# A hybrid decoder layer in fp32: 35 of 76 projection units as seven products of quarters, with a weight ring of three slots around them

## The chip, the cores and the metric

The kernel runs on one core of a Trainium2 chip. The metric is the device time of one execution, in microseconds (us). Everything is fp32. In the profile TensorE is PE (its weight loads are PEld), VectorE is DVE, ScalarE is ACT, GpSimd is POOL, and SyncE, whose queue issues the weight transfers, is SP.

## The reference, cut to what matters

```python
h = _rmsnorm(x, norm_mix_g) * (1 + sc1) + sh1                # x: 256 prompt rows and 8*4 sample rows, 2048 wide
z, xbc, dt_raw, glu_in, gate_ssd, gate_conf = _split(h @ w_in, IN_SPLITS)
...                                                          # depthwise conv and SSD scan over xbc -> y
ssd_branch = y.reshape(bsz, t, SSD_INNER) @ w_ssd_out
u = u_a * jax.nn.sigmoid(u_g)
v, cconv_new = _causal_dwconv(u, cconv0, conf_conv_w, conf_conv_b)
v = jax.nn.silu(_layernorm(v, conf_ln_g, conf_ln_b))
conf_branch = v @ w_conf_out
mixed = (jax.nn.sigmoid(gate_ssd) * ssd_branch + jax.nn.sigmoid(gate_conf) * conf_branch) @ w_o
x = x + g1 * mixed
h2 = _rmsnorm(x, norm_ffn_g) * (1 + sc2) + sh2
x = x + g2 * _hier_moe(h2, ...)                              # 32 experts, top 2
```

sh1 to g2 are six vectors per sequence, silu(c) @ w_ada + b_ada.

## The kernel before, in words

All 288 tokens are handled together, channels on the partitions. A projection is cut into **units** of 256 output columns (2 MB of weights, [128, 16, 256] in SBUF). Such a unit is two chunks of 128 columns; each chunk is 16 matmuls of a 128x128 weight tile on 288 token columns, summed in one PSUM bank. The profile counts an fp32 matmul as two records, so a unit has 64. The chunks of the units take banks 0 to 3 in turn.

Weights come through a **ring** of four slots of 2 MB. SP issues every transfer in program order; before each it waits until PE has finished the unit that had the slot (a wait on the bank's semaphore, or on `ada_used`). The phases stand in the list `PHASES`: a letter is a unit, "p" and "c" are projection units, "a" is one eighth of a 2048-wide segment of w_ada (2 MB too, but 16 matmuls of 9 columns of weights against 512; it is short on PE). In order: ada (16 a), glu (`WOVEN`, "ppca" eight times), z1 ("papapapa"), co (w_conf_out, "aaaapppppppp"), xbc (12 p), z2 (4 p), then the SSD stage with its 8 gate units gs inside, so (w_ssd_out, "aaaappappappapap"), wo (w_o, "paapaapaapaapppp"), and the MoE stage: 32 experts of 6 MB each, through the ring and two slots in `work`. A phase name with a number counts its p units from 0 here: wo 1 is the second p of wo. Experts' first transfers are issued within wo (`first_expert`, ahead of its ninth unit) and behind it.

Each engine has its own written order. DVE takes the finished banks (co: times the gate; xbc: copies and four conv taps; so: times gate, sum into `merged`; wo: residual, `x_mid`), ACT those of z1 and z2 (SiLU). Between the p units of wo PE also does the router's work: L1656 and L1661 before wo 1, L1669 before wo 2 (it waits for copies by ACT, L1124 and L1128, that follow ACT's work on the chunks of wo 1), and L1626 and L1642 (square sums and router logits of four chunks) before wo 3, 5 and 7. The logits wait for `xs_s`, a small multiply of the 32 sample columns of each chunk on POOL (L823). In the kernel before POOL has little else to do from the end of glu to the MoE stage.

## Time and profile before

| | us |
|---|---|
| three runs | 2097.65, 2104.06, 2116.82 |
| median | 2104.06 |
| the profiled execution, first to last instruction | 2100.8 |
| PE busy in it | 1912.3 (91%) |
| DVE, ACT, POOL busy | 739.8, 243.7, 272.6 |

The profiled execution is 3.3 us below the median; the runs spread by 19 us. No other time is given for it than its span. A row of the profile names the engine, the line of the program, what is written and read, and times in us from the first instruction.

### The profile page before, as it was taken

The page shows a single profiled execution, that of the slowest core. Times are in us where ns is not written, and L with a number is a line of the kernel's source. Part 1 is how long each engine was busy: PE and PEld are TensorE (multiplying, and loading weights), DVE is VectorE, ACT ScalarE, POOL GpSimd, SP SyncE. Part 2 cuts the span into 40 slices and gives each one's busy share as a digit, 9 for nine tenths or more (in the row PEclk, how much of TensorE's full clock was granted, in tenths as well). Part 3 has the DMA queues.
Part 4 walks back from the last instruction along what each step waited for, and adds up shares of the span by engine and source line. Part 5 has one row for each costly group of instructions (what it writes and reads, how often), then busy time and mean ns, then how long its engine had stood idle before and what let it go on. Part 6 is the DMA issues. An engine that isn't in the chain of part 4 may idle for free.

```text
span 2100.8 us, 32538 instructions
## 1 busy us (share of the span) xinstructions
PE 1912.3 (91%) x12849; PEld 1396.9 (66%) x12849; DVE 739.8 (35%) x1622; ACT 243.7 (12%) x591; POOL 272.6 (13%) x454
## 2 busy tenths in 40 slices
PE   7599999999989999999999999999989987777774
PEld 3177777776757777777776757776777765555552
DVE  3135756656120132331655641110033232222224
ACT  1010000002140000002222220011120100000002
POOL 1013341506000000000111110010001111111111
PEclk9799999999999999999999999999989999999997
DMA  9965754553684433426544475659539999999984
GB/s 380 394 232 181 279 191 162 168 188 137 245 280 140 146 121 120 150 90 186 150 122 148 148 236 176 221 215 366 190 125 422 423 422 423 423 420 409 403 354 176
DMA packets 243667, 512.57 MB, mean 244 GB/s; under 512 B 18048, under 2 KB 208700, under 8 KB 213684
## 3 DMA queue, kind: packets, MB, share of 16 engines
q1 hardware_dynamic: 232765, 494.75, 64.3%
q0 software_dynamic: 10784, 16.21, 2.2%
q8 instruction: 79, 1.29, 0.3%
q14 instruction: 39, 0.31, 0.0%
HBM read 498.70 MB, written 37.15 MB: 255 GB/s over the span
## 4 chain that ended last, share of the span: by engine, by line
PE 76%; DMA 19%; DVE 2%; ACT 1%; issue 1%; POOL 0%; DVEq 0%; SPq 0%; POOLq 0%; ACTq 0%
PE bank L1324 45%; DMA ring<-in_w_exp_down 13%; PE bank L1559 6%; PE bank L1332 6%; PE bank L1843 4%; PE bank L1866 3%; PE bank L1343 3%; DMA ring<-in_w_ada 3%; PE bank L1545 1%; PE bank L1574 1%; PE bank L1591 1%; PE bank L1392 1%; PE bank L1828 1%; PE bank L1552 1%; DMA ring<-in_w_conf_out 1%
## 5 line engine op out<-in xcount | busy, mean ns | idle before, releaser
L1324 PE MATMUL bank<-hT,ring 128*128 128x288 f32 x2304 | 566.1, 408 | 3.1 <-DVE hT L2038 3.1
L1324 PEld LDWEIGHTS bank<-hT,ring 128*128 128x128 f32 x2304 | 439.4, 191 | 132.0 <-issue 11.0
L1324 PE MATMUL bank<-work,ring 128*128 128x288 f32 x1536 | 379.3, 409 | 5.6 <-DMA ring<-in_w_conf_out 4.1
L1324 PEld LDWEIGHTS bank<-work,ring 128*128 128x128 f32 x1536 | 292.7, 191 | 93.8 <-issue 5.2
L1866 PE MATMUL bank<-ring,work 128*64 128x512 f32 x512 | 116.9, 598 | 31.6 <-DMA ring<-in_w_exp_down 28.6
L1843 PE MATMUL bank<-ring,work 128*64 128x128 f32 x2048 | 120.3, 276 | 27.1 <-DMA ring<-in_w_exp_gate 14.1
L1843 PE MATMUL bank<-work 128*64 128x128 f32 x2048 | 120.2, 277 | 25.1 <-DMA work<-in_w_exp_up 12.7
L1843 PEld LDWEIGHTS bank<-ring,work 128*64 128x64 f32 x2048 | 114.0, 138 | 40.1 <-issue 25.3
L1843 PEld LDWEIGHTS bank<-work 128*64 128x64 f32 x2048 | 114.4, 139 | 37.6 <-issue 21.2
L2099 DVE SCALAR_TENSOR_TENSOR rs<-work,vcol,rs 128x256 f32<-128x256 f32 x232 | 133.4, 575 | 0.0
L1559 PE MATMUL bank<-hT,ring 128*128 128x288 f32 x512 | 130.0, 413 | 0.0
L2099 DVE SCALAR_TENSOR_TENSOR stat<-work,vcol,stat 128x256 f32<-128x256 f32 x232 | 128.1, 552 | 0.0
L1343 PE MATMUL bank<-ring,work 128*9 128x512 f32 x768 | 99.6, 645 | 30.2 <-DMA ring<-in_w_ada 26.7
L1332 PE MATMUL bank<-hT,ring 128*128 128x288 f32 x512 | 125.5, 406 | 0.0
L1559 PEld LDWEIGHTS bank<-hT,ring 128*128 128x128 f32 x512 | 97.0, 192 | 32.4 <-ACT work L1083 3.9
L1332 PEld LDWEIGHTS bank<-hT,ring 128*128 128x128 f32 x512 | 97.3, 190 | 26.9
L2518 DVE TENSOR_TENSOR work<-bank,work 128x128 f32<-128x128 f32 x32 | 9.3, 292 | 262.1 <-PE bank L1843 262.1
L1866 PEld LDWEIGHTS bank<-ring,work 128*64 128x64 f32 x512 | 35.2, 136 | 92.7 <-issue 90.7
L851 POOL DMA_INDIRECT y_rows<-work,meta_i x30 | 30.4, 1012 | 402.6 <-DVE work L2512 387.7
L1343 PEld LDWEIGHTS bank<-ring,work 128*9 128x9 f32 x768 | 19.3, 94 | 91.2 <-issue 53.0
L2510 DVE SCALAR_TENSOR_TENSOR hT<-bank,work,hT 128x512 f32<-128x512 f32 x60 | 45.1, 751 | 72.7 <-PE bank L1866 68.0
L740 POOL TENSOR_TENSOR work<-work 128x128 f32<-128x128 f32 x124 | 63.8, 514 | 9.7
(428 smaller groups left out, 1415.6 us busy)
## 6 DMA issues: line engine op xcount, KB each, us to landing
ring<-in_w_in SPq DMA_DIRECT2D x52, 2048.0 KB, 8.2
ring<-in_w_ada SPq DMA_DIRECT2D x48, 2048.0 KB, 11.9
ring<-in_w_exp_down SPq DMA_DIRECT2D x32, 2048.0 KB, 28.2
work<-in_w_exp_gate SPq DMA_DIRECT2D x16, 2048.0 KB, 27.7
work<-in_w_exp_up SPq DMA_DIRECT2D x16, 2048.0 KB, 28.1
ring<-in_w_exp_gate SPq DMA_DIRECT2D x16, 2048.0 KB, 27.7
ring<-in_w_exp_up SPq DMA_DIRECT2D x16, 2048.0 KB, 28.2
ring<-in_w_conf_out SPq DMA_DIRECT2D x8, 2048.0 KB, 9.9
```

Of the source, the lines that this page charges most:

```text
L740: pool.link(gp, gp.tensor_tensor(acc_s, acc_s, tmp_s, ALU.add))
L851: gp.indirect_dma_start(out=y_rows, out_offset=bass.IndirectOffsetOnAxis(meta_i[:, 1, e:e + 1], 0), in_=yev[:, e % 2], in_offset=None, bou ...
L1324: mm = nc.tensor.matmul(bank[b][:, 0:T], ring[:, s, kk, j * P:(j + 1) * P], rhs[:, kk], start=(kk == 0), stop=(kk == KC - 1))
L1332: mm = nc.tensor.matmul(bank[b][:, 0:T], ring[:, s, kk, j * P:(j + 1) * P], rhs[:, kk], start=(kk == 0), stop=(kk == KC - 1))
L1343: mm = nc.tensor.matmul(bank[b][32 * q:32 * q + NSEQ], cT[:, kk], ada_slot(s)[:, row, 512 * q:512 * (q + 1)], start=(kk == 0), stop=(kk == ...
L1392: mm = nc.tensor.transpose(bank[b][:, t0:t0 + rows], xrow[0:rows, q, c * P:(c + 1) * P], ident[0:rows, 0:rows])
L1545: mm = nc.tensor.transpose(bank[b][:, n * P:(n + 1) * P], s0[:, par, 4 * b + n], ident[:])
L1559: mm = nc.tensor.matmul(bank[4][:, 0:T], ring[:, 2 * gg + k // 2, kk, par * P:(par + 1) * P], hT[:, kk], start=(kk == 0), stop=(kk == KC - 1))
L1843: mm = nc.tensor.matmul(bank[b][WIN * f:WIN * (f + 1), 0:P], hw[:, p, h0:h0 + WIN], eslot(s)[:, UC * kk + P * f:UC * kk + P * f + P], star ...
L1866: mm = nc.tensor.matmul(bank[6 + n][WIN * dh:WIN * (dh + 1)], hid[:, p, WIN * f:WIN * (f + 1)], eslot(s)[:, c0:c0 + 512], start=(f == 0), ...
L2099: ins = ve.scalar_tensor_tensor(out=out, in0=u, scalar=tap, in1=cacc[j][:, 0:NP], op0=ALU.mult, op1=ALU.add)
L2510: math.link(ve, ve.scalar_tensor_tensor(out=atmp, in0=bank[6 + n][:], scalar=column(gate_p, e), in1=g2h[:, half], op0=ALU.mult, op1=ALU.mult))
```

## The change: what it does

**Seven products.** In 35 units (co 1 to 7, xbc 1 to 11, z2 0 to 3, so 1 to 7, wo 1 to 6) the weights W (2048x256) and the activations X (2048x288) are cut into quarters, 1024 rows by 128 and by 144 columns. The 2x2 product of quarters is made with seven products (Winograd's form of Strassen's method) in place of eight; `seven()` on PE issues 7 times 8 matmuls of 128x128 weights on 144 columns. POOL makes the weight sums of each unit (`weight_sums`: three to a scratch area, one in place) and, once for co, xbc, so and wo, the four sums of the activation quarters (`rhs_sums`; z2 uses those of xbc). Products that two results need are copied out of the bank by ACT while the bank goes on accumulating (`hold`), and DVE adds them at the end (`join`); only then does the old reader of the bank go on.

**Ring of three.** The scratch of the sums and of the held products is ring slot 3. So co, xbc, z2, so and wo use slots 0 to 2 alone; ada, glu, z1 and gs keep four. `PLAN` says which unit has which slot, and who had it before: in wo every p from wo 0 to wo 4 has slot 1. The experts' first slots change to match.

**Saved x.** The sums for xbc lie in xT, so x is written to DRAM (2.4 MB) at the start of glu and read back at the start of the SSD stage. The loops over chunks in co, xbc, so and wo are written out, and several semaphores are shared; that changes no work.

The core of the diff (the reading and writing of x, `released`, and the rewritten loops are left out):

```diff
+SHORT = ("co", "xbc", "z2", "so", "wo")
+SEVEN = [("co", n) for n in range(1, 8)] + [("xbc", n) for n in range(1, 12)] + [("z2", n) for n in range(4)]
+SEVEN += [("so", n) for n in range(1, 8)] + [("wo", n) for n in range(1, 7)]
+ORDER = {unit: f for f, unit in enumerate(SEVEN)}
+    plan, held, at = {}, {}, 0
+    for name, units in PHASES:
+        if name == "gs" or name not in SHORT:
+            at = 0
+        for u in range(len(units)):
+            s = at % (RING - 1 if name in SHORT else RING)
+            plan[name, u] = (s, len(held.setdefault(s, [])), held[s][-1] if held[s] else None)
+            held[s].append((name, u))
+            at += 1
+        if name == "gs":
+            at = 0
+    return plan, {s: len(h) for s, h in held.items()}, {s: h[-1] for s, h in held.items()}
...
-        SLOT_OF = [(4, 5, 0), (1, 2, 3)]
+        SLOT_OF = [(4, 5, 2), (0, 1, 3)]
...
+            def rhs_sums(name, src):
+                (b11, b12), (b21, b22) = [[src[:, HK * r:HK * (r + 1), HT * q:HT * (q + 1)] for q in range(2)] for r in range(2)]
+                t1, t2, t3, t4 = RHS[name]
+                for dst, x_, y_ in ((t1, b12, b11), (t2, b22, t1[0][1]), (t4, b21, t2[0][1]), (t3, b22, b12)):
+                    for k0, d_ in dst:
+                        k = slice(k0, k0 + d_.shape[1])
+                        pool.link(gp, gp.tensor_tensor(d_, x_[:, k], y_[:, k], ALU.subtract))
...
+            def weight_sums(name, n, between=None):
+                f, u = ORDER[name, n], [v for v, kind in enumerate(UNITS[name]) if kind == "p"][n]
+                s, r, _ = PLAN[name, u]
+                (a11, a21), (a12, a22) = [[ring[:, s, HK * r_:HK * (r_ + 1), P * q:P * (q + 1)] for q in range(2)] for r_ in range(2)]
+                s1, s2, s4 = wsum
+                gp.wait_ge(slot_loaded[s], 16 * (r + 1))
+                if f:
+                    gp.wait_ge(S["wsum_used"], 2 * f - 1)
+                gp.tensor_tensor(s1, a21, a22, ALU.add).then_inc(S["wsum_ready"], 1)
+                if f:
+                    gp.wait_ge(S["wsum_used"], 2 * f)
+                gp.wait_ge(S["wsum_ready"], 4 * f + 1)
+                gp.tensor_tensor(s2, s1, a11, ALU.subtract).then_inc(S["wsum_ready"], 1)
+                if between:
+                    between()
+                if f:
+                    last, m = SEVEN[f - 1]
+                    b, k = banks_of(m)[0]
...
+            def scaled_samples(c):
                 gp.wait_ge(S["x_mid"], c + 1)
                 gp.tensor_tensor(bl(hT[:, c:c + 1, NP:T]), bl(xT[:, c:c + 1, NP:T]), bc(scaleA[:, c:c + 1, 1:NSEQ], NL),
                                  ALU.mult).then_inc(S["xs_s"], 1)
+            for c in range(KC):
+                if c % 2 == 0 and ("wo", c // 2 + 2) in ORDER:
+                    weight_sums("wo", c // 2 + 2, lambda: [scaled_samples(c), scaled_samples(c + 1)])
+                elif ("wo", c // 2 + 2) not in ORDER:
+                    scaled_samples(c)
...
+            def hold(name, n, between=None):
+                f = ORDER[name, n]
+                (a_, _), (b_, _) = banks_of(n)
+                if f >= 2:
+                    ac.wait_ge(S["joined"], f - 1)
+                ac.wait_ge(S["wsum_used"], 2 * f + 1)
+                ac.activation(held_p[f % 2][:, 0:T], bank[a_][:, 0:T], ACT.Copy).then_inc(S["held"], 1)
+                if between:
+                    between()
+                ac.wait_ge(S["wsum_used"], 2 * f + 2)
+                ac.activation(held_p[f % 2][:, T:T + HT], bank[b_][:, HT:T], ACT.Copy).then_inc(S["held"], 1)
             def square(src, dst, of_quarter=None, done=0):
...
+                fill(name, a_, ka)
+                product(bank[a_], 0, quarter(0, 0), part(0, 0), first=True)
+                pe.wait_ge(S["rsum_ready"], rsum)
+                pe.wait_ge(S["wsum_ready"], 4 * f + 1)
+                product(bank[a_], 1, summed(0), right_sum(0)).then_inc(S["wsum_used"], 1)
+                fill(name, b_, kb)
+                product(bank[b_], 0, quarter(1, 1), right_sum(3), first=True)
+                pe.wait_ge(S["wsum_ready"], 4 * f + 2)
+                product(bank[b_], 1, summed(1), right_sum(1)).then_inc(S["wsum_used"], 1)
+                pe.wait_ge(S["held"], 2 * f + 1)
+                product(bank[a_], 0, quarter(1, 0), part(1, 0))
+                pe.wait_ge(S["wsum_ready"], 4 * f + 3)
+                product(bank[a_], 1, summed(2), part(1, 1), last=True).then_inc(bank_ready[a_], 1)
+                pe.wait_ge(S["held"], 2 * f + 2)
+                pe.wait_ge(S["wsum_ready"], 4 * f + 4)
+                product(bank[b_], 1, quarter(0, 1), right_sum(2), last=True).then_inc(bank_ready[b_], 1)
...
+            def join(name, n):
+                f = ORDER[name, n]
+                (a_, ka), (b_, kb) = banks_of(n)
+                p1, p5, p6 = [held_p[f % 2][:, HT * j:HT * (j + 1)] for j in range(3)]
+                lo, hi = slice(0, HT), slice(HT, T)
+                ve.wait_ge(S["held"], 2 * f + 2)
+                dve.link(ve, ve.tensor_tensor(p6, p6, p1, ALU.add))
+                take(name, a_, ka)
+                dve.mark(ve.tensor_tensor(bank[a_][:, hi], bank[a_][:, hi], p6, ALU.add))
+                take(name, b_, kb)
+                dve.link(ve, ve.tensor_tensor(p1, bank[b_][:, hi], p1, ALU.add))
+                dve.mark(ve.tensor_tensor(bank[b_][:, lo], bank[b_][:, lo], p1, ALU.add))
+                dve.link(ve, ve.tensor_tensor(bank[b_][:, hi], p1, p5, ALU.add))
+                ve.sem_inc(S["joined"], 1)
```

**PE, the unit co 1** (banks 2 and 3). Before:

```order
L1303 MATMUL bank5<-ident,work 128x128 [waits bank_free5,part_ready]
L1303 MATMUL bank5<-ident,work 128x128 x3
L1324 MATMUL bank2<-work,ring 128x288 [waits bank_free2,slot_loaded1]
L1324 MATMUL bank2<-work,ring 128x288 x15
L1324 MATMUL bank3<-work,ring 128x288 [waits bank_free3]
L1324 MATMUL bank3<-work,ring 128x288 x15
```

Now (the seventh product, of bank3, follows and waits for `wsum_ready` and `held`):

```order
L1480 MATMUL bank2<-work,ring 128x144 [waits bank_free2,slot_loaded1]
L1480 MATMUL bank2<-work,ring 128x144 x7
L1480 MATMUL bank2<-work,ring 128x144 [waits wsum_ready,rsum_ready]
L1480 MATMUL bank2<-work,ring 128x144 x7
L1480 MATMUL bank3<-work,ring 128x144 [waits bank_free3]
L1480 MATMUL bank3<-work,ring 128x144 x7
L1480 MATMUL bank3<-work,ring 128x144 [waits wsum_ready]
L1480 MATMUL bank3<-work,ring 128x144 x7
L1480 MATMUL bank2<-work,ring 128x144 [waits held]
L1480 MATMUL bank2<-work,ring 128x144 x7
L1480 MATMUL bank2<-work,ring 128x144 [waits wsum_ready]
L1480 MATMUL bank2<-work,ring 128x144 x7
```

Two sums of 16 matmuls have become seven of 8; four of them wait for POOL's sums and two for ACT's copies.

**SP in wo**, from the load of wo 0 (the first `in_w_o`) to that of wo 3. Before:

```order
L485 DMA ring<-in_w_o 128x16x256 [waits ada_used]
L475 DMA ring<-in_w_ada 128x2x2048 [waits bank_ready1]
L475 DMA ring<-in_w_ada 128x2x2048 [waits ada_used]
L485 DMA ring<-in_w_o 128x16x256 [waits bank_ready3]
L475 DMA ring<-in_w_ada 128x2x2048 [waits bank_ready1]
L475 DMA ring<-in_w_ada 128x2x2048 [waits ada_used]
L485 DMA ring<-in_w_o 128x16x256 [waits ada_used]
L475 DMA ring<-in_w_ada 128x2x2048 [waits bank_ready3]
L600 DMA work<-in_w_exp_gate 128x4096 [waits merged]
L600 DMA work<-in_w_exp_up 128x4096
L475 DMA ring<-in_w_ada 128x2x2048 [waits ada_used]
L485 DMA ring<-in_w_o 128x16x256 [waits ada_used]
```

Now:

```order
L537 DMA ring<-in_w_o 128x16x256 [waits bank_ready1]
L526 DMA ring<-in_w_ada 128x2x2048 [waits ada_used]
L526 DMA ring<-in_w_ada 128x2x2048 [waits bank_ready3]
L537 DMA ring<-in_w_o 128x16x256 [waits bank_ready1]
L526 DMA ring<-in_w_ada 128x2x2048 [waits ada_used] x2
L537 DMA ring<-in_w_o 128x16x256 [waits bank_ready3]
L526 DMA ring<-in_w_ada 128x2x2048 [waits ada_used]
L626 DMA work<-in_w_exp_gate 128x4096 [waits merged]
L626 DMA work<-in_w_exp_up 128x4096
L526 DMA ring<-in_w_ada 128x2x2048 [waits ada_used]
L537 DMA ring<-in_w_o 128x16x256 [waits bank_ready1]
```

The transfers stand in the same order. Before, the load of wo 1 (the second `in_w_o`) waited for so's last unit and that of wo 2 for a unit a; now each load of a p unit waits for the bank of the p unit just before it (bank_ready1, then 3, then 1).

**POOL in wo**, the end of its set-up and the sample columns (hT<-xT,scaleA). Before:

```order
L817 MEMSET work 64x1 [waits pool_step]
L816 MEMSET work 64x1 [waits pool_step]
L817 MEMSET work 64x1 [waits pool_step]
L823 TENSOR_TENSOR hT<-xT,scaleA 128x32 [waits pool_step,x_mid,scale_ready]
L823 TENSOR_TENSOR hT<-xT,scaleA 128x32 [waits x_mid] x9
L827 TENSOR_TENSOR work<-work,rbias 128x108 [waits rb_out]
L823 TENSOR_TENSOR hT<-xT,scaleA 128x32 [waits x_mid] x6
```

Now:

```order
L905 MEMSET work 64x1 [waits pool_step]
L816 TENSOR_TENSOR ring<-ring 128x1024 [waits pool_step,wsum_used,slot_loaded1,scale_ready]
L820 TENSOR_TENSOR ring<-ring 128x1024 [waits wsum_ready,wsum_used]
L912 TENSOR_TENSOR hT<-xT,scaleA 128x32 [waits x_mid] x2
L828 TENSOR_TENSOR ring<-ring 128x1024 [waits wsum_ready,bank_ready2]
L829 TENSOR_TENSOR ring<-ring 128x8x128
L816 TENSOR_TENSOR ring<-ring 128x1024 [waits wsum_used,slot_loaded1]
L820 TENSOR_TENSOR ring<-ring 128x1024 [waits wsum_ready,wsum_used]
L912 TENSOR_TENSOR hT<-xT,scaleA 128x32 [waits x_mid] x2
L828 TENSOR_TENSOR ring<-ring 128x1024 [waits wsum_ready,bank_ready0]
L829 TENSOR_TENSOR ring<-ring 128x8x128
```

The multiplies of chunks 2 and 3 (the second x2) now stand behind the first two sums of wo 3, the first of which waits for wo 3's weights to land (`slot_loaded1`).

## Rows read from the trace of the kernel before

**Rows 1.** The page: the span in 40 slices, PE and its clock
```profile
PE   7599999999989999999999999999989987777774
...
PEclk9799999999999999999999999999989999999997
```

**Rows 2.** The chain that ended last, in order of time (start us, us)
```profile
729.94 219.16 PE bank L1324 x896
...
1531.79 2.68 PE bank L1688 x24
```

**Rows 3.** Xbc and MoE windows: PE, PEld, DVE, ACT, POOL, clock, DMA share, GB/s
```profile
726.00:917.00 191.00, 191.00 (x815) 149.61 (x815) 58.09 (x175) 16.07 (x28) 0.00 (x0) 0.99 0.41 132
1720.00:2046.00 326.00, 247.95 (x3074) 183.66 (x3072) 93.67 (x143) 11.10 (x40) 39.53 (x39) 0.99 0.99 406
```

**Rows 4.** PE over time in the SSD stage (start us, us)
```profile
1210.79 0.38 PE L1565 MATMUL bank<-work 128*128 128x128 f32 x2
...
1211.24 0.39 PE L1567 MATMUL bank<-work 128*128 128x128 f32 x2
```

**Rows 5.** POOL and DVE lines, duration ns min/median/max
```profile
L780 POOL TENSOR_TENSOR work<-work,rs x16: 1895/1897/1898, 987.6 to 1216.7; 128x1024 f32<-128x1024 f32 x16
...
L2099 DVE SCALAR_TENSOR_TENSOR rs<-work,vcol,rs x232: 471/577/678, 143.9 to 516.3; 128x256 f32<-128x256 f32 x116
...
L2212 DVE SCALAR_TENSOR_TENSOR work<-work,vcol x72: 484/485/489, 741.1 to 920.5; 128x256 f32<-128x256 f32 x72
```

**Rows 6.** PE over time where co begins
```profile
579.56 1.90 PE L1343 MATMUL bank<-ring,work 128*9 128x512 f32 x16
...
599.29 17.48 PE L1324 MATMUL bank<-work,ring 128*128 128x288 f32 x64 [4.13 <-DMA ring<-in_w_conf_out]
```

**Rows 7.** SP over time in wo
```profile
1416.14 0.37 SPq L475 DMA_DIRECT2D ring<-in_w_ada  x1
...
1419.73 0.38 SPq L485 DMA_DIRECT2D ring<-in_w_o  x1
```

**Rows 8.** DMA issues of SP in three windows (last column: us to landing)
```profile
ring<-in_w_o SPq DMA_DIRECT2D x1, 2048.0 KB, 8.2
...
ring<-in_w_ada SPq DMA_DIRECT2D x1, 2048.0 KB, 7.3
...
ring<-in_w_o SPq DMA_DIRECT2D x1, 2048.0 KB, 25.7
```

**Rows 9.** PE where so begins
```profile
1232.44 3.35 PE L1343 MATMUL bank<-ring,work 128*9 128x512 f32 x16 [3.50 <-ACT work L1083]
...
1245.23 17.00 PE L1324 MATMUL bank<-work,ring 128*128 128x288 f32 x69 [0.53 <-DMA ring<-in_w_ssd_out]
```

**Rows 10.** PE in wo, from the end of its first unit
```profile
1394.88 3.62 PE L1343 MATMUL bank<-ring,work 128*9 128x512 f32 x32
...
1400.33 15.79 PE L1324 MATMUL bank<-work,ring 128*128 128x288 f32 x64
...
1422.67 0.60 PE L1669 MATMUL bank<-work 9*128 9x36 f32 x4 [3.00 <-ACT work L1128]
...
1423.47 17.30 PE L1324 MATMUL bank<-work,ring 128*128 128x288 f32 x64
...
1444.74 1.19 PE L1642 MATMUL bank<-hT,work 128*64 128x288 f32 x8
1445.86 15.79 PE L1324 MATMUL bank<-work,ring 128*128 128x288 f32 x64
1461.58 3.62 PE L1343 MATMUL bank<-ring,work 128*9 128x512 f32 x32
```

**Rows 11.** A window of PE in wo: PE busy, granted clock, DMA share, GB/s
```profile
1423.50:1425.50 2.00, 2.00 (x8) 0.50 0.99 426
```

**Rows 12.** DVE at the end of so
```profile
1377.95 0.45 DVE L2323 TENSOR_TENSOR work<-work,bank 128x288 f32 x1 [6.60 <-PE bank L1324]
1378.65 0.46 DVE L2325 TENSOR_TENSOR work<-work  x1 [0.25 <-DVE work L2323]
```

541 lines of the change are left out of this document (297 added, 244 removed).

## The prediction

> **What bounds the kernel now.** I read the page first: PE is busy in nine tenths or more of nearly every slice from the third to the twenty-ninth, with the granted clock in its highest tenth, and less in the last quarter [rows 1]. The chain of waits then says of what: in xbc and the first half of z2 it is one unbroken piece of the projection matmul, 896 records in 219.16 us, 0.2446 us a record, so a unit of 64 records costs 15.65 us [rows 2]. A matmul saved there is time saved. In the MoE stage the transfers are the bound, 406 GB/s at a DMA share of 0.99 while PE has gaps [rows 3]; it is not changed, and moves with the end of wo. So the sum is: PE time saved in the 35 units, less what the entries and exits of the phases cost with three slots and with a join behind a unit. Steady stretches and borders are separate questions, and the borders need the views of single waits.
>
> **The seven products.** A unit of the new kind has 7 x 8 matmuls, 112 records of 144 columns, where 64 of 288 stood. No row has 128x128 weights on 144 columns. The nearest, on 128 columns, are three products in the SSD stage, where four records take 0.45 us, 0.112 a record [rows 4], and 24 transposes in 2.68 us, 0.112 too, though the bank changes every eight records [rows 2]. So the weight load, one for each record, is hidden at 128 columns, and the change of bank is not seen. Between 0.112 at 128 and 0.2446 at 288 columns a straight line gives 0.1253 at 144, and a unit of 14.03 us. Bounds: at exactly half of a long record (0.1223) it is 13.7, a saving of 1.95; from above, if each of the seven groups with its waits cost 0.1 us beside, 14.7, a saving of 0.95. I take 14.03, next to measured rows: 1.62 saved, times 35 is **56.7 us**; the ends are 33 and 68.
>
> **POOL's sums** are four operations on 1024 columns a unit; that size took 1.90 us [rows 5], so 7.6 us of every 14. The first waits for product 2 of the unit before, the second for product 4, the third for product 6, each two products or more (2 us each) ahead of its use; POOL is free again before the next unit's turn. Nothing at steady state waits for it. `rhs_sums` (4 x 1152 columns, some 8.6 us by the same row) starts while an eight-form unit of 15.65 us runs, except for wo, where a unit, two a and the router's work lie ahead of its use. Cost 0, and if that cover went, 8.6 us for each of four phases. ACT's copies for `held` have two products (4 us) to hide in, and DVE's join lies beside the next unit, whose banks are the other two. Queued behind ACT's wait in `hold` is the SiLU of the unit before, and behind DVE's wait in `join` the reading of the banks; both are wanted a unit later. These cost 0 inside a phase; at its end they are in the open (below). Writing x in glu and reading it back lie beside PE-bound work: a 2 MB load alone lands in 8.2 us [rows 8], and glu has 15 us between loads. Cost 0, at most 8.
>
> **The entry of co.** Before, the first two a had been fetched early, and the first p started at 599.29 after a wait of 4.13 [rows 6]. By the plan a0 of co now takes the slot of z1's last p, which ends at 579.56 [rows 6], and a1 and a2 are issued behind it on the same queue. Five transfers must land before the first p: a load alone takes 7.3 [rows 8], and each behind it 5.5: a w_ada load issued at 1416.14 landed at 1423.4, the fourth one behind it at 1419.73 + 25.7 = 1445.4, 22.0 us for four [rows 7, 8]. So 579.6 + 7.3 + 4 x 5.5 = 608.9: **9.6 us** lost. Bounds: 0, if all goes as before, and 15.
>
> **The entry of so** has three units prefetched in place of four. The last a is issued when the first is used, 1232.44 + 3.35 = 1235.8, and lands 7.3 later; the first p lands 5.5 behind it, 1248.6, where it started at 1245.23 [rows 9]. With PE idle beforehand its clock falls: after 3.00 us idle, a unit of wo took 17.30 in place of 15.79, its first 2 us at a granted clock of 0.50, that is 1.2 GHz [rows 10, 11]. So 3.4 + 1.5 is **4.9 us**.
>
> **The ends of z2 and so.** Behind the last unit DVE now adds the held parts, four dependent steps of half a bank, and only then are its two chunks read. A full-bank step took 0.45 with 0.25 to the next [rows 12], so some 1.5 us for the join, and 1.2 for the one chunk more that waits at the end of so: **1.5 + 2.7 us**.
>
> **wo** is where three slots hurt. "paapaa": each p has slot 1, so its load is issued at the end of the p before it, and only two a, 3.6 us, lie between [rows 10]. Alone it lands in 8.2 [rows 8].
> - wo 1: 5.45 us from the end of wo 0 before (1394.88 to 1400.33) [rows 10]; now 8.2. Lost 2.7.
> - wo 2: ended by ACT's copies, 7.3 us behind wo 1's end [rows 7, 10]. They come behind the join and one chunk more: 9.8. Lost 2.5.
> - wo 3: count from wo 1's end. wo 2's load lands at 8.2, then come one a, two expert loads, one a and wo 3's load, at 5.5 each: 35.7. wo 2 itself ends at 9.8 + 14.0 + 1.5 = 25.3. The logits L1642 before wo 3 want POOL's multiplies of chunks 2 and 3, which now stand behind two weight sums of wo 3, which wait for its load: 3.8 us, and then the logits, 1.1 [rows 5, 10]. It starts at 35.7 + 5.3 = 41.0 with the short multiplies, 15.7 behind wo 2's end, before 5.1. Lost 10.6.
> - wo 4: 8.2 for 3.6. Lost 4.6.
> Then two loads are always ahead. Sum 20.4, and the fallen clock at wo 3 and 4, half of that at wo 1: 3.8. **24.2 us**; from 10 (loads overlapping better) to 32.
>
> **The sum**: 9.6 + 4.9 + 4.2 + 24.2 = 42.9 lost, 56.7 gained, 13.8 net. The profiled execution would go from 2100.8 to 2087; on the median of 2104.06, which lies 3.3 above it, **2090 us**.
>
> **The rivals.** (A) *The borders cost half*, because the transfers behind one another go faster or a neighbour's wait hides them: lost 21, net 35, 2069. For it: a wait before may cover part; against: [rows 7, 8] show what such a queue does in wo itself. (B) *Slower: the products do not follow one another without a gap.* A unit has ten semaphore waits where three stood; if each cost PE 0.14 us, a unit takes 15.4, 0.25 is saved, 9 in all, less 43: 34 slower, 2138. The deciding point is a unit of 14.4 us: above it the kernel is slower. Against it are the two rows at 0.112 [rows 2, 4], one of them with a change of bank; no row shows such a price, and none has this many waits. (C) *DVE and POOL get in each other's way in xbc.* For it: the same DVE form of 256 columns took 577 ns in glu, beside POOL's work, and 485 in xbc, where POOL did nothing [rows 3, 5]. DVE was busy 58.09 us of 191 there, 4.8 a unit [rows 3], and the join adds 2; with all of POOL's 7.6 laid end to end that is 14.4, just over the unit's 14.03, and the waits between them could make it 15: 11 units by 1 us, 2101. (D) *The change does not do what it says*, a wait in each unit keeping PE at the old 15.65: that is 43 slower, 2147; nothing in the order of the waits asks for it.
>
> On (C) the Trainium skill ("SBUF — State Buffer", Who interferes with whom) says that a DVE instruction with two SBUF inputs and a GpSimd one that reads SBUF cannot run at once: the later one blocks until the other ends. By that rule (C) would stand at its full price, 2101. The trace agrees as far as it goes, with the 577 against 485 ns.
>
> **How the numbers follow.** About 1%, 21 us, is what a measurement of this kernel can tell from no change. Forecast 0.50 (2090, its own range 2078 to 2103); A 0.20; B 0.14; C 0.10; D 0.06. A and a sixth of the forecast lie beyond -1%: faster 0.28. B and D, and nothing else, lie beyond +1%: slower 0.20. Same 0.52. The range reaches from A's far side to the near part of B: 2064 to 2128.
>
> **What would show it.** In the changed profile: a unit of the new kind in xbc at 14.0 us of PE without idle (over 14.4 refutes the gain); the first w_conf_out matmul 29 us behind the end of z1's last p; PE waiting on `in_w_o` before wo 1, 3 and 4, and before wo 3 the logits waiting on POOL; the MoE stage as long as before. I am wrong if PE shows waits on POOL or ACT within xbc, if experts' first transfers come too late and the MoE stage grows, or if the borders are half or double the 43.

## The result

The changed kernel takes **2100.4 us** (median, 2095.2 to 2105.6, 18 runs), the kernel before 2107.4 us (2097.65 to 2116.8, 18 runs) beside it: a ratio of 0.9968, 95% interval 0.9955 to 0.9981. It is 0.32% faster, 7 us, where 14 were forecast. Later runs were each compared with runs of the kernel before made with them; their ratios are used below.

The two profiled executions, 2100.8 and 2103.0 us from first to last instruction, differ by +2.2. A run's time is some 1.8 us longer than that length (2104.8 for 2103.0), so the execution of before lay about 4.8 us under its median and this one 4.4 over: 9 us of what follows is the difference between two runs. The page of after: the slices of PE and its granted clock [rows 1], and what each engine was busy.

```profile
PE 1871.5 (89%) x14529; PEld 1463.2 (70%) x14529; DVE 949.3 (45%) x1797; ACT 263.5 (13%) x659; POOL 646.2 (31%) x611
...
PE   7599999999979999989999989987989987777774
...
PEclk9899999999989999999989989998979999999997
```

PE's clock was 0.974 in the mean before and is 0.960: there are more places where it stops and comes back slowly. Where the time went is read from the starts of the same PE rows in both traces. Lengths in us, each from one row's start to the next one's, and what the forecast had put down for the difference. Two kernels of the experiments stand beside them.

| stretch of PE | before | after | difference | forecast | ring3 | final |
|---|---|---|---|---|---|---|
| start to co's first p | 599.3 | 611.3 | +12.0 | +9.6 | 610.8 | 597.8 |
| co | 127.8 | 116.2 | -11.6 | -11.3 | 127.5 | 117.5 |
| xbc, z2 to the tail's transposes | 221.9 | 200.7 | -21.2 | -21.1 | 223.4 | 198.4 |
| rest of z2, to SSD's first gate product | 39.0 | 45.2 | **+6.2** | **-1.7** | 38.4 | 37.2 |
| SSD and so's entry | 257.3 | 264.2 | +7.0 | +4.9 | 257.2 | 260.0 |
| so | 133.9 | 125.0 | -8.9 | -8.6 | 136.1 | 130.9 |
| wo | 152.6 | 167.2 | +14.6 | +14.5 | 168.3 | 135.7 |
| router | 29.7 | 34.1 | **+4.3** | **0** | 32.9 | 34.1 |
| experts to the end | 539.3 | 539.1 | -0.2 | 0 | 539.6 | 539.1 |

(Stretches end at the same rows' starts; wo ends with its last unit. In "final" two ada units, 3.6 us, have moved from wo to the end of so's row, and one, 1.8 us, from the first row to co's.) The rows of the changed kernel behind the entries, the products and wo, PE over time (start us, busy us; in brackets the idle time before it and what ended it), answering to [rows 2, 6, 9, 10]:

```profile
595.23 2.52 PE L1456 MATMUL bank<-ring,work 128*9 128x512 f32 x16 [3.84 <-DMA ring<-in_w_ada]
...
611.31 18.52 PE L1427 MATMUL bank<-work,ring 128*128 128x288 f32 x64 [4.13 <-DMA ring<-in_w_conf_out]
...
730.98 1.32 PE L1648 MATMUL bank<-ident,acum 128*32 128x128 f32 x12 [1.30 <-DVEq L2350]
732.23 17.80 PE L1427 MATMUL bank<-hT,ring 128*128 128x288 f32 x64
749.86 2.12 PE L1480 MATMUL bank<-hT,ring 128*128 128x144 f32 x16
...
937.11 1.91 PE L1661 MATMUL bank<-ident,work 128*27 128x128 f32 x8 [6.98 <-ACTq L1152]
938.81 3.26 PE L1480 MATMUL bank<-hT,ring 128*128 128x144 f32 x16
...
1237.63 17.68 PE L1427 MATMUL bank<-work,ring 128*128 128x288 f32 x64 [5.19 <-DMA ring<-in_w_ssd_out]
...
1362.63 15.79 PE L1427 MATMUL bank<-work,ring 128*128 128x288 f32 x64 [2.70 <-DVE work L2496]
1386.77 2.23 PE L1480 MATMUL bank<-work,ring 128*128 128x144 f32 x16 [2.91 <-DMA ring<-in_w_o]
...
1409.32 1.04 PE L1830 MATMUL bank<-work 9*128 9x36 f32 x4 [4.48 <-ACT work L1243]
...
1442.06 1.39 PE L1803 MATMUL bank<-hT,work 128*64 128x288 f32 x4 [8.23 <-POOL hT L912]
...
1467.04 15.52 PE L1480 MATMUL bank<-work,ring 128*128 128x144 f32 x112 [4.71 <-DMA ring<-in_w_o]
1484.67 27.71 PE L1480 MATMUL bank<-work,ring 128*128 128x144 f32 x224
1514.05 15.79 PE L1427 MATMUL bank<-work,ring 128*128 128x288 f32 x64
```

The entries are near the forecast: co's first p stands 29.7 us behind z1's last (29 forecast). The unit of seven products is cheaper than forecast: seven of them in xbc are 784 records in 96.06 us of the chain, 0.1225 us a record, 13.72 us a unit. But the old unit is cheaper too. The 15.65 us of the forecast comes from 14 units of xbc [rows 2], and their first records ran at a fallen clock; in co, before, they did not:

```profile
617.04 108.81 PE L1324 MATMUL bank<-work,ring 128*128 128x288 f32 x448
...
729.87 10.44 PE L1324 MATMUL bank<-hT,ring 128*128 128x288 f32 x35
```

That is 0.243 us a record in co and 0.298 in the first 10 us of xbc, where the granted clock was 0.58 and 0.56 in the first two stretches of 2 us and 1.00 behind them. At full clock the old unit takes 15.5 us, so one unit saves 1.8 us and not 1.62, and 35 save **63 us**, not 56.7. (The expectations below were written with 1.93 and 67.5, from the 15.65.) Co and xbc come out at the forecast sizes since this larger gain is taken back at their borders: co's first unit took 18.52 us where it took 17.48 before, and ahead of xbc stand a wait of 1.30 us and again a first unit at a fallen clock (17.6 us from its start to the next row's, 17.3 before). Two errors cancel there.

What was not in the sum is the row of the tail's transposes: PE waits 6.98 us at L1661 for ACT. Before, the same transposes had no wait:

```profile
948.94 2.78 PE L1500 MATMUL bank<-ident,work 128*27 128x128 f32 x24
```

DVE's busiest rows in xbc, before and after (count, busy us and mean ns, idle before):

```profile
L2212 DVE SCALAR_TENSOR_TENSOR work<-work,vcol 128x256 f32<-128x256 f32 x63 | 30.6, 485 | 9.3 <-DVE work L2210 3.2 <-DVE work L2212 0.3
...
L2210 DVE TENSOR_SCALAR work<-work,vcol 128x256 f32<-128x256 f32 x21 | 7.4, 354 | 0.7 <-issue 0.7
```

```profile
L2385 DVE SCALAR_TENSOR_TENSOR work<-work,vcol 128x256 f32<-128x256 f32 x66 | 53.2, 806 | 2.4
L2239 DVE TENSOR_TENSOR ring<-ring 128x144 f32<-128x144 f32 x11 | 26.9, 2443 | 5.7 <-ACT ring L1024 5.7
L2383 DVE TENSOR_SCALAR work<-work,vcol 128x256 f32<-128x256 f32 x22 | 26.4, 1198 | 0.3 <-ACT work L1128 0.3
```

Beside POOL's sums DVE's operations are stretched in the mean from 485 to 806 ns and from 354 to 1198, and the join's first add takes 2443 ns for 144 columns. In xbc this costs PE nothing, since between 740 and 925 us it waits for no one, although the chain of waits runs through DVE there (27.5% of it from 735 to 930 us is DVE L2385): a chain through an engine is no proof that PE waited for it. It costs where DVE has a long piece of work with PE behind it. That is the tail of xbc, 128x768 operations, after:

```profile
912.86 2.61 DVE L2393 COPY work<-work 128x576 f32<-128x576 f32 x1
915.61 2.49 DVE L2396 COPY work<-vcol 128x768 f32<-128x768 f32 x1
918.14 0.96 DVE L2399 TENSOR_TENSOR work<-work,vcol 128x768 f32<-128x768 f32 x1
919.13 3.00 DVE L2400 TENSOR_TENSOR work<-work 128x768 f32<-128x768 f32 x1
...
934.33 0.31 DVE L2239 TENSOR_TENSOR ring<-ring 128x144 f32<-128x144 f32 x1
```

Before, the eight additions and products took 0.96 us each, the two copies 0.47 and 0.56; now it is 20.9 us in all for 8.7. z2's first join stands behind them (934.33). ACT, too, waited for this work, 11.44 us; its eviction of z2's first unit stands behind the join, and its copies of the tail rows, for whose banks PE waits, behind the eviction:

```profile
934.27 0.84 ACT L1159 ACTIVATE work<-work 128x768 f32<-128x768 f32 x1 [11.44 <-DVEq L2401]
935.84 0.71 ACT L1078 ACTIVATE work<-bank 128x288 f32<-128x288 f32 x2 [0.73 <-DVEq L2246]
936.44 0.57 ACT L1149 ACTIVATE work<-bank 27x512 f32<-27x512 f32 x1
```

### The profile page after: what moved, and what is told of

It is laid out like the page before. It is cut to its first block, busy times and chain, and to the rows that moved or that the text cites. A ratio compares the mean times of both kernels' runs of the same rounds, so it can differ in the third digit from the quotient of the medians.

```text
span 2103.0 us, 36068 instructions
## 1 busy us (share of the span) xinstructions
PE 1871.5 (89%) x14529; PEld 1463.2 (70%) x14529; DVE 949.3 (45%) x1797; ACT 263.5 (13%) x659; POOL 646.2 (31%) x611
## 4 chain that ended last, share of the span: by engine, by line
PE 64%; DMA 22%; DVE 10%; issue 1%; ACT 1%; POOL 1%; SPq 0%; DVEq 0%; POOLq 0%; ACTq 0%
PE bank L1427 25%; PE bank L1480 15%; DMA ring<-in_w_exp_down 14%; PE bank L1720 6%; DMA ring<-in_w_ada 5%; PE bank L2004 4%; PE bank L2027 3%; DVE work L2385 3%; PE bank L1456 2%; DVE work L2383 1%; DMA ring<-in_w_o 1%; DVE ring L2239 1%; DVE bank L2245 1%; PE bank L1706 1%; PE bank L1735 1%
## 5 line engine op out<-in xcount | busy, mean ns | idle before, releaser
L1427 PE MATMUL bank<-hT,ring 128*128 128x288 f32 x1856 | 459.1, 410 | 3.1 <-DVE hT L2199 3.1
L1427 PEld LDWEIGHTS bank<-hT,ring 128*128 128x128 f32 x1856 | 355.5, 192 | 109.3 <-issue 11.0
L1480 PE MATMUL bank<-work,ring 128*128 128x144 f32 x1792 | 229.4, 291 | 7.9 <-DMA ring<-in_w_o 7.6
L1480 PEld LDWEIGHTS bank<-work,ring 128*128 128x128 f32 x1792 | 226.2, 194 | 14.1 <-DMA ring<-in_w_o 8.7
L1480 PE MATMUL bank<-hT,ring 128*128 128x144 f32 x1168 | 151.4, 287 | 0.0
L1480 PEld LDWEIGHTS bank<-hT,ring 128*128 128x128 f32 x1168 | 147.3, 191 | 0.1
L2004 PE MATMUL bank<-ring,work 128*64 128x128 f32 x2048 | 117.7, 274 | 29.5 <-DMA ring<-in_w_exp_gate 14.6
L2004 PEld LDWEIGHTS bank<-ring,work 128*64 128x64 f32 x2048 | 111.3, 137 | 42.7 <-issue 26.0
L1720 PE MATMUL bank<-hT,ring 128*128 128x288 f32 x512 | 131.1, 415 | 0.0
L816 POOL TENSOR_TENSOR ring<-ring 128x1024 f32<-128x1024 f32 x35 | 82.5, 2357 | 157.0 <-PE bank L1480 60.1
L2239 DVE TENSOR_TENSOR ring<-ring 128x144 f32<-128x144 f32 x35 | 52.8, 1508 | 165.1 <-ACT ring L1024 164.8
L1480 PE MATMUL bank<-xT,ring 128*128 128x144 f32 x960 | 122.5, 286 | 0.0
L1720 PEld LDWEIGHTS bank<-hT,ring 128*128 128x128 f32 x512 | 97.6, 193 | 32.7 <-ACT work L1198 3.9
L1480 PEld LDWEIGHTS bank<-xT,ring 128*128 128x128 f32 x960 | 119.6, 190 | 0.0
## 6 DMA issues: line engine op xcount, KB each, us to landing
ring<-in_w_ada SPq DMA_DIRECT2D x48, 2048.0 KB, 12.8
```

The lines of the kernel that those rows point to most:

```text
L816: gp.tensor_tensor(s1, a21, a22, ALU.add).then_inc(S["wsum_ready"], 1)
L1427: mm = nc.tensor.matmul(bank[b][:, 0:T], ring[:, s, kk, j * P:(j + 1) * P], rhs[:, kk], start=(kk == 0), stop=(kk == KC - 1))
L1480: mm = nc.tensor.matmul(bank_[:, HT * q:HT * (q + 1)], weights(kk), right(kk), start=first and kk == 0, stop=last and kk == HK - 1, skip_g ...
L1720: mm = nc.tensor.matmul(bank[4][:, 0:T], ring[:, 2 * gg + k // 2, kk, par * P:(par + 1) * P], hT[:, kk], start=(kk == 0), stop=(kk == KC - 1))
L2004: mm = nc.tensor.matmul(bank[b][WIN * f:WIN * (f + 1), 0:P], hw[:, p, h0:h0 + WIN], eslot(s)[:, UC * kk + P * f:UC * kk + P * f + P], star ...
L2239: dve.link(ve, ve.tensor_tensor(p6, p6, p1, ALU.add))
```

## The experiments

Two theories of where the sevens' 63 us went. **Theory 1**: the ring of three slots, at the entries and in wo. **Theory 2**: the sums on GpSimd, which slow VectorE and stand in queues that TensorE waits for. Numbers are medians, ratios against the kernel before.

**ring3**: the changed kernel in eight products.

```diff
-SEVEN = [("co", n) for n in range(1, 8)] + [("xbc", n) for n in range(1, 12)] + ...
+SEVEN = []
```

> The changed kernel with every projection unit back in its eight products: no sums on GpSimd, no copies aside and no joins on ScalarE and VectorE; what stays is the ring of three slots in co, xbc, z2, so and wo, the later first expert loads and x written to DRAM and read back. It prices the ring by itself. Theory 1 (the three-slot ring takes back most of what the products gain): the two entries lose 9.9 and 5.9 us as in the changed kernel, wo some 5, so about 20 us over the kernel before, 2128. Theory 2 (the sums and their contention take it back, the ring costs little): at most 8 us over, 2115. In either case the sevens' own gain is what lies between this run and the changed kernel (2100).

Measured 2138.8 us, ratio 1.0161 (1.0139 to 1.0183). The ring by itself costs 33 us, more than either theory said, and the sevens are worth 38 on top of it. By the table it loses 11.5 ahead of co, 15.7 in wo and 3.2 in the router, the last of which is clock (see below). Waits in wo stand at the same places as with the sevens:

```profile
1417.50 15.79 PE L1410 MATMUL bank<-work,ring 128*128 128x288 f32 x64 [2.88 <-DMA ring<-in_w_o]
1439.52 0.92 PE L1813 MATMUL bank<-work 9*128 9x36 f32 x4 [2.69 <-ACT work L1226]
...
1468.21 15.79 PE L1410 MATMUL bank<-work,ring 128*128 128x288 f32 x64 [2.44 <-DMA ring<-in_w_o]
```

So both theories have a part: 33 us ring, and 63 - 38 = 25 us on the side of the sums, the copies and the joins.

**silent**: GpSimd signals without summing.

```diff
-                gp.tensor_tensor(s1, a21, a22, ALU.add).then_inc(S["wsum_ready"], 1)
+                gp.sem_inc(S["wsum_ready"], 1)        (the same for the other three)
```

> The changed kernel in which GpSimd makes none of the four weight sums of a unit: it waits as before and only signals, so the products use stale sums and the output is wrong in all 35 units; the order of everything else is unchanged. It shows what VectorE's work in xbc costs without GpSimd beside it. Theory 2 (contention of GpSimd and VectorE): VectorE's rows in xbc and in the tail work behind it fall back to those of the kernel before (0.485 us instead of 2.68, 0.56 instead of 3.00), TensorE's wait of 7.0 us ahead of the third z2 unit goes, and the time is 8 to 15 us under the changed kernel, about 2089. Theory 1 (loads and the ring): the rows may fall, but the time falls by no more than 3 us, 2098, and the wait of 8.2 us ahead of the fourth wo unit turns into a wait for its load. If the router is upset by the wrong values, only stages ahead of the experts count.

Measured 2083.6 us, 0.9901 (0.9877 to 0.9925): 17 us under the changed kernel, where theory 2 said 8 to 15. Not all of it is the sums. The profiled execution is 22.1 us shorter, of which 14.4 lie ahead of the router (7.6 at the end of z2, 3.6 in wo, 2.3 in SSD); the router and the experts, which see wrong values here and vary between the other kernels too, give 7.7. So the sums explain some 14 of the 25 us; the rest is with the copies and joins, the orders in wo that stay, and clock, and this run doesn't divide it. VectorE's rows in xbc fell back wholly:

```profile
L2385 DVE SCALAR_TENSOR_TENSOR work<-work,vcol 128x256 f32<-128x256 f32 x66 | 32.1, 486 | 2.4
...
L2383 DVE TENSOR_SCALAR work<-work,vcol 128x256 f32<-128x256 f32 x22 | 7.8, 354 | 0.3 <-issue 0.3
```

and PE's 6.98 us wait at the tail is gone. That GpSimd's work is what slows VectorE is thereby shown; ahead of wo's logits 4.50 of the 8.23 us stayed. The Trainium skill ("SBUF — State Buffer", Who interferes with whom) has a rule for it: a DVE instruction with two SBUF inputs, or one in a two-port mode, which a copy or a tensor_scalar can enter, and a GpSimd one that reads SBUF exclude each other, and the later one waits for the whole of the other. By that rule an operation here is either its own length or that plus up to one sum of 2.35 us, and so it is: 0.96 or 3.00, 0.35 or 2.25.

**z2_order**: the order of the work behind that wait.

```diff
   (VectorE, in the four taps of the tail)
+                if k == 1:
+                    join("z2", 0)
   (ScalarE)
             hold("z2", 1)
-            ac.wait_ge(S["xpad_ready"], 2)
-            ac.activation(xbcT[:, :, NP:T], tmps, ACT.Silu).then_inc(S["xbc_ready"], 1)
             z2_silu(0)
             xtail_rows()
+            ac.wait_ge(S["xpad_ready"], 2)
+            ac.activation(xbcT[:, :, NP:T], tmps, ACT.Silu).then_inc(S["xbc_ready"], 1)
```

> The changed kernel with two steps moved at z2: VectorE joins z2's first unit after two of the four taps of the tail work instead of behind all of them, and ScalarE evicts that unit and copies the tail rows ahead of the SiLU of the tail instead of behind it. Theory 2 (the slowed tail work is what TensorE waits for there): the 7.0 us wait of TensorE on the tail's transposes falls under 2 us, the clock does not dip behind it, and SSD's first gate product starts at about 967 instead of 973.5: 6 us less, 2094. Rival (another wait is close behind): TensorE waits at the third z2 unit's first bank or for the hold instead, 0 to 2 us less, 2099.

Measured 2093.9 us, 0.9952 (0.9935 to 0.9968): 3 to 7 us less. The wait of 6.98 is two of 0.26 and 0.16, and the transposes to SSD's first matmul take 32.9 us for 41.2. The matmuls behind ran at a fallen clock, which gave back 2.7 us ahead of the first gate product and 1.9 in it:

```profile
927.41 0.62 PE L1661 MATMUL bank<-ident,work 128*27 128x128 f32 x4 [0.26 <-ACTq L1152]
...
964.79 9.96 PE L1720 MATMUL bank<-hT,ring 128*128 128x288 f32 x32
```

By the stretches of the table this border gains 5.7 us. VectorE is as slow as before: the wait was order, the slowing only its trigger.

**wo_alt**: `WO_UNITS = "papapapapapapaap"` for `"paapaapaapaapppp"`.

> The changed kernel with another order of wo's sixteen units: papapapapapapaap in place of paapaapaapaapppp. With three slots and the old order all of the first five p units fall into one slot, so that each can load only while two a units run; in the new order each load has a p and an a unit to hide behind. Theory 1 (loads behind the ring are what wo waits for): TensorE's idle time in wo, 22.6 of 167.3 us, falls by 8 to 15 us, 2089. Rival (the bytes, not their order, or GpSimd's sums and multiplies set wo's pace): at most 3 us less, 2098; the turn of the last ada segment now lies behind the last p unit and may cost 1 us ahead of the router.

Measured 2100.7 us, 0.9973 (0.9957 to 0.9989): nothing. The rival is right in size and wrong in its reason, for the waits for loads went from 9.6 us to 3.0 and others grew:

```profile
1408.79 1.04 PE L1830 MATMUL bank<-work 9*128 9x36 f32 x4 [10.73 <-ACT work L1243]
...
1508.38 17.36 PE L1427 MATMUL bank<-work,ring 128*128 128x288 f32 x64 [3.04 <-DMA ring<-in_w_o]
1528.93 4.43 PE L1849 MATMUL bank<-ident,hT 128*128 128x128 f32 x24 [2.75 <-ACT mod L980]
```

ScalarE copies the router's rows behind two scaled chunks, which want the join of the unit that PE has just left.

**wo_pool**: old order of units, two queues mended.

```diff
   (GpSimd)
-                    weight_sums("wo", c // 2 + 2, lambda: [scaled_samples(c), scaled_samples(c + 1)])
+                    scaled_samples(c)
+                    scaled_samples(c + 1)
+                    weight_sums("wo", c // 2 + 2)
   (ScalarE, at wo's third unit: the two copies out of banks 6 and 7 ahead of
    scaled_chunk(2) and scaled_chunk(3) instead of behind them)
```

> The changed kernel with its order of units kept and two orders inside wo changed: GpSimd multiplies the sample columns of two chunks ahead of the next unit's weight sums instead of between them, and ScalarE copies the router's prepared rows ahead of the scaled chunks of wo's third unit instead of behind them. Theory 1 (GpSimd's multiplies wait behind sums that wait for a late load): TensorE's 8.23 us ahead of the logits at the fourth wo unit and its 4.48 us ahead of the router's rows at the third both go, but the fourth unit then waits for its own load, so 4 to 8 us less, 2094. Rival (the loads set the pace of wo and every such wait turns into a wait for a load): 0 to 2 us less, 2099.

Measured 2094.1 us, 0.9937 (0.9917 to 0.9956), 6.3 less. Both waits became shorter waits for loads, as theory 1 had it:

```profile
1406.41 17.02 PE L1485 MATMUL bank<-work,ring 128*128 128x144 f32 x112 [4.05 <-DMA ring<-in_w_o]
...
1433.45 15.48 PE L1485 MATMUL bank<-work,ring 128*128 128x144 f32 x112 [2.32 <-DMA ring<-in_w_o]
```

**wo_new**: loads and queues together.

```diff
   (with the edits of wo_pool)
-WO_UNITS = "paapaapaapaapppp"
+WO_UNITS = "apapapapapapaapp"
-            stream("wo", between=first_expert)
+            stream("wo")
+            first_expert(16)
   (TensorE: the wait for merged stands ahead of the first p unit)
```

> The changed kernel with the two orders inside wo of the run wo_pool, and three things more: wo's units in the order apapapapapapaapp, so that three slots give every load an a and a p unit to hide behind and the first a unit runs while VectorE finishes so; TensorE waits for the merged rows only ahead of the first p unit; and the first expert's gate and up weights are loaded behind wo's last load instead of between the eighth and the ninth. Theory 1 (loads in three slots, the 4 MB of expert weights between them and the orders of GpSimd and ScalarE make up wo's 22.6 us of idle TensorE): idle time in wo falls under 8 us, 13 us less, 2087. Rival (wo's bytes: 32 MB in 167 us and POOL's sums set the pace whatever the order): at most 4 us less, 2097. If the experts' start then waits for its weights, that shows behind the router.

Measured 2081.4 us, 0.9885 (0.9864 to 0.9907): 19 less, where 13 were said. But idle time in wo fell to 12.9 us, not under 8: 6.50 ahead of the logits, 5.54 for a load and 0.87. In the profiled execution so and wo together are 15.3 us shorter, and the router is 4.8 shorter by its clock. Wo was short of both a load and a queue, so mending either alone showed the other; how much of the rest belongs to the late expert weights and how much to the moved wait for `merged`, no run divides. The experts took 538.6 us: their late weights cost nothing.

**co_order** and **co_fix**: co's entry.

```diff
-CO_UNITS = "aaaapppppppp"
+CO_UNITS = "aaapappppppp"
-        if name == "gs" or name not in SHORT:
+        if name in ("gs", "co") or name not in SHORT:
             at = 0
+        at += name in ("xbc", "z2")        (co_fix only)
```

> The changed kernel with co's entry reordered: co's units take the ring's slots from slot 0 on, where z1's third p unit and third a unit were, instead of from slot 2, which z1's last p unit holds, and co's first p unit stands ahead of the fourth a unit (aaapappppppp for aaaapppppppp). The first two loads can then be issued while z1's last p unit still runs. Theory 1 (the ring of three loses 9.9 us here because four loads follow one another behind z1's last p unit): w_conf_out's first product starts 6 to 9 us sooner than at 611.3, and the time is 2094. Rival (vb, its layer norm and SiLU are late anyway, or GpSimd's sums of co's right-hand side): it starts at most 3 us sooner, 2098.

Measured 2102.6 us, 0.9993 (0.9980 to 1.0005). Co began 13.2 us sooner (1.8 of it the a unit that moved behind the first p), and SSD's start gave it all back:

```profile
972.64 1.97 PE L1706 MATMUL bank<-ident,work 128*128 128x128 f32 x8 [12.20 <-DMA work<-in_state_ssm]
```

SyncE's own rows say why: gs's first weights could be issued only at 956.26, since their slot 0 now held z2's last unit (in the changed kernel at 941.72), and the states stand behind them in the queue.

```profile
929.83 0.34 SPq L578 DMA_DIRECT2D out<-work  x1
956.26 2.48 SPq L537 DMA_DIRECT2D ring<-in_w_in  x2
958.86 8.93 SPq L583 DMA_DIRECT2D work<-in_state_ssm  x2
```

> The run co_order with one slot of the ring skipped where xbc begins and one where z2 begins. In co_order w_conf_out's first product started 13.2 us sooner and xbc with it, but TensorE then waited 12.20 us at SSD's start for in_state_ssm: its loads stand in SyncE's queue behind gs's first weights, whose slot 0 now held z2's last p unit. With the two skips z2's last unit lies in slot 2 again. Theory (the collision of slots at the gs border ate co's gain): the wait of 12.20 us goes, SSD's first gate product starts at about 963, and the time is 9 to 12 us under the changed kernel, 2090. Rival (SSD's start waits for the bytes: two gs units and the first states are 5 MB): the wait only shrinks to 6 us or more, 2096.

Measured 2090.2 us, 0.9924 (0.9904 to 0.9944), as said: the wait is gone.

**so_order**: `SO_UNITS = "aapaaappappappap"`.

> The changed kernel with so's units in the order aapaaappappappap for aaaappappappapap, and the broadcasts of the group norm ahead of the third unit instead of the fourth: so's first p unit then uses a slot that was filled during SSD, where in the changed kernel it waited 5.19 us for a load behind two others. Theory (so's entry is bound by loads in three slots): so's first p product starts 4 to 6 us sooner after SSD's end, 2096. Rival (VectorE's 16 normalisations of zb are not ready that early, and the two a units moved behind it wait for their loads instead): within 1.5 us of the changed kernel, 2100.

Measured 2107.5 us, 1.0004 (0.9992 to 1.0016), 7 us over the changed kernel, which neither side had said. So's first p did begin 6 us sooner after SSD's end (12.8 us behind the first a unit for 18.7), but the two a units moved behind it then waited, and the unit after them too:

```profile
1254.61 3.30 PE L1456 MATMUL bank<-ring,work 128*9 128x512 f32 x16 [4.18 <-DMA ring<-in_w_ada]
1260.62 3.90 PE L1480 MATMUL bank<-work,ring 128*128 128x144 f32 x16 [2.72 <-DMA ring<-in_w_ssd_out]
```

As I read it, the same loads are needed sooner by then, and PE pays for two slow starts instead of one; no run takes the two apart. It was left out of what follows.

**comb** (z2_order, co_order, wo_new) and **comb3** (z2_order, co_fix, wo_new with `WO_UNITS = "aapapapapapapapp"`).

> All four re-orderings together on the changed kernel: z2_order, co_order, and all of wo_new. If the losses are separate places on TensorE's path, their gains add: 6.5 (z2_order, measured) + 6 (co) + 13 (wo) = 25 us less than the changed kernel, 2075. If each only moves its wait to the next border, less than half of that, 2090.

Measured 2082.2 us, 0.9881 (0.9858 to 0.9904), no better than wo_new alone: co_order's wait for in_state_ssm, 11.13 us here, swallowed the rest.

> All re-orderings together: z2_order, co_fix, the two orders inside wo, the merged wait ahead of the first p unit, the expert weights behind wo's last load, and wo's units as aapapapapapapapp (comb had apapapapapapaapp, and waited 5.61 us for the load ahead of the seventh p unit). Comb stood at 2082. If the 11.13 us wait for in_state_ssm at SSD's start and the 5.61 us one in wo are what kept its gains from adding up, it falls by 12 to 16 us to 2068. Rival (new waits take their place at so's entry and the router): 2077 or more.

Measured 2058.5 us, 0.9779 (0.9756 to 0.9802), better than said.

**ring3_new**: ring3 with comb3's orders.

> The run ring3 (ring of three slots, every unit as eight products, no sums) with the re-orderings of comb3 that apply to it: co_fix, ScalarE's order in wo, the merged wait, the late expert weights, wo's units as aapapapapapapapp. The difference to comb3 is what 35 units of seven products are worth when little else waits. The rows give 15.65 - 13.72 = 1.93 us a unit, 67.5 us for 35. Theory (the sums' cost was in waits that the re-orderings remove): 55 to 65 us above comb3, about 2130. Rival (sums, copies and joins cost TensorE time that no order removes): 45 us or less above comb3, about 2112; between ring3 and the changed kernel it was 38.4.

Measured 2110.7 us, 1.0010 (0.9993 to 1.0026). With these orders the ring of three stands 4 us over the kernel before, not 33 (12 over before_new, below), and comb3 is 52 us under it. That lies between theory and rival; of the sevens' 63 us, 11 were still missing. In comb3 one wait was left that ring3_new doesn't show, called "issue" by the profile; ScalarE's rows tell what it is:

```profile
1402.31 2.28 PE L1808 MATMUL bank<-hT,work 128*64 128x288 f32 x8 [6.49 <-issue]
```

```profile
1398.88 0.44 ACT L1224 ACTIVATE work<-xT 128x288 f32<-128x288 f32 x1 [10.92 <-DVE xT L2519]
...
1401.93 0.24 ACT L1253 ACTIVATE work<-bank 128x108 f32<-128x108 f32 x1
```

The copy that frees the logits' bank stands behind scaled chunks that wait for DVE, and PE starts 0.1 us behind its end.

**final**: comb3 with that copy ahead of the scaled chunks of wo's fourth unit.

> The run comb3 (2058.5) with one order more: ScalarE copies the router's bias rows out of bank 7 ahead of the scaled chunks of wo's fourth unit instead of behind them, since TensorE waits for that bank 6.49 us ahead of the first logits. Theory (VectorE's late join of the third unit holds ScalarE, which holds the bank): the wait goes, 4 to 6 us less, 2053. Rival (the logits' multiplies of GpSimd stand behind its sums and end within 1 us of the same time): at most 1.5 us less, 2057.

Measured **2048.4 us**, 0.9736 (0.9712 to 0.9760), 2.6% under the kernel before: 9 to 10 less than comb3 where 4 to 6 were said. The two profiled executions differ by 3.2: wo is 8.7 us shorter, and the router (34.1 for 30.8) and the experts (539.1 for 536.8) took 5.6 of it back. Wo has PE busy for its whole length, the granted clock at 0.99:

```profile
1341.80:1477.50 135.70, 135.70 (x1026) 115.51 (x1027) 41.42 (x75) 27.08 (x70) 70.59 (x69) 0.99 0.72 261
```

**final_silent**: final without the sums.

> The run final in which GpSimd only signals and makes none of the weight sums; the products of all 35 units use stale sums and the output is wrong. Theory (what is left of the loss is GpSimd's sums and VectorE slowed beside them): 8 to 14 us under final, 2042. Rival (it is ScalarE's copies and VectorE's joins, which stay): 0 to 3 us under final, 2051.

Measured 2052.7 us, 0.9754 (0.9732 to 0.9776): no faster than final. The theory fell: the sums, though VectorE is as slow beside them as ever (774 ns in xbc for 485), cost nothing once nobody waits behind it. The 4 us above final are not explained, and the intervals overlap: both profiled executions take 2050.7 us, with z2's end and SSD 7.1 us longer here (gate products of 10.20 and 9.55 us for 8.03) and the router 4.0 and the experts 2.6 shorter. The rival named the copies and joins as what was left. Against ring3_new, final has 62 of the sevens' 63 us, so little is left for them; ring3_new lacks final's last order, whose wait its trace doesn't show.

**before_new**: the kernel before with final's orders of wo.

> The kernel before (eight products, ring of four slots) with the re-orderings of wo that final has: units as aapapapapapapapp, TensorE's wait for the merged rows ahead of the first p unit, ScalarE's two copies ahead of its scaled chunks, the first expert's weights behind wo's last load. TensorE idles only 3.1 of 152.7 us in wo there, so by that theory it gains at most 3 us, 2102, and nearly all of final's gain over the kernel before belongs to the seven products. Rival (less DMA beside the products also frees the so border and the router): 6 us or more, 2098.

Measured 2098.6 us, 0.9975 (0.9962 to 0.9987): 5 to 8 us less, nearer to the rival. In the profiled execution so and wo are 5.2 us shorter and SSD with so's entry 3.9, where 3.1 us of idle time was all that the theory counted. So of final's 58 us under the kernel before, 50 are left against a kernel before with the same orders in wo.

## Why the prediction was wrong

Its account of the borders held, its sum left two of them out.

- *A unit at 14.03 us for 15.65*: 13.72, inside the bounds, for 15.5, since the 15.65 held a fallen clock. The saving is 1.8 us a unit, 63 in all, 6 more than forecast.
- *Change of bank, waits between the products, POOL's sums within a phase*: 0. PE shows no wait between 740 and 925 us, though a sum took 2.35 us and not 1.90. Rival B did not occur, nor D.
- *Entry of co 9.6*: 10.0, and 1.0 of clock. *Entry of so 4.9*: 5.9 up to the first product and 1.9 of clock in it; the end of so 1.8 for 2.7. *wo 24.2*: with 9.7 for six sevens it gave +14.5, measured +14.6. Against the units' true gain of 10.8 wo lost 25.4: 3.0, 1.9, 11.3 and 4.8 ahead of wo 1 to 4 (2.7, 2.5, 10.6 and 4.6 forecast) and 4.3 of clock (3.8). Each named wait is there: loads before wo 1 and 4, ACT's copies at wo 2, the logits on POOL's multiplies at wo 3 (8.23). Silent, wo_pool and wo_new support the reasons.
- *The end of z2, 1.5* is **the step that failed**. By the table this border came out 7.9 us over the forecast. The step counted the join's own length, and not that DVE's tail work stands ahead of that join, stretched by POOL's sums, and that ACT's eviction and the transposes' banks hang behind it. Z2_order removed it by order alone. Rival C had the contention right and its place wrong: it looked for it in xbc's steady state, where it costs PE nothing, and named no queue behind it.
- *Nothing for the end of co*: 1.30 us of wait, and 0.5 and 0.3 more of fallen clock in the transposes L1648 and in xbc's first unit.
- *Router unchanged*: +4.3 us, in the same instructions. There the granted clock is 0.73 for 0.85 before. In the profiled kernels this stretch took 29.3 to 34.1 us, with the sevens (34.1 in final, 29.3 in wo_new) and without (29.7 before, 32.9 in ring3). The waits in it are as before, so it is clock; nothing ties it to the change, and what tips it stays open. It is the second largest part of the miss between the two profiled executions, and may be chance. SSD's +1.1 beyond so's entry is of the same kind: one gate product of 10.64 us (9.59 before).
- *MoE and glu unchanged*: the experts took 0.2 less, and the start was 2.0 longer up to the end of z1, 1.0 of it ahead of glu.

These come to the 16 us by which the two profiled executions stand apart from the forecast of -13.8. By medians the miss is 7, which the end of z2 alone would cover. That co, xbc and wo came out within 0.3 us is partly luck: the gain of a unit was put too low and the losses around it too low as well. My first reading in the experiments was wrong too: I put the ring at 20 us, and it was 33, because in wo queues and loads each hid the other.

## What to carry to other kernels

Cost a change that puts work on an idle engine not by the steady loop, but by asking, for each engine that it slows, which long piece of work has TensorE's banks queued behind it: the sums cost TensorE nothing in the loop, and 7.6 us at one border, until a join was moved. Where a ring loses a slot, look at which slot each unit falls into: one pattern of units put every p into the same slot, one shift of a slot in co cost 12 us three phases later, at SSD's start, and with the slots and queues in order the smaller ring cost 4 to 12 us for 33. Mend loads and queues together, for either alone showed 0 to 6 of 19 us. Price a unit from rows at full clock: an average over a long row can hold a slow start. And judge the change in the frame that suits it: the same 35 units were worth 38 us in the first order and 62 in the last.
